# Sparse attention of the prompt: weighting the index heads on TensorE, and a search that opens at mean and deviation

### What does this kernel compute?

```python
dots = einsum('bthd,bsd->bths', iq, ik_all) * (D_IDX ** -0.5)      # 8 index heads of 64
score = einsum('bth,bths->bts', iw * (H_IDX ** -0.5), relu(dots))
score = where(kpos // 64 <= qpos // 64, score, -inf)
sel_score, sel = top_k(score, 256)
logits = einsum('btkgd,btnkd->btkgn', qg, k_sel) * (HEAD_DIM ** -0.5) + rel_bias[t5_bucket(sel_pos - qpos)]
out = einsum('btkgn,btnkd->btkgd', softmax(where(valid, logits, -inf)), v_sel)
```

### What does the change do?

- Queries of the index are loaded so that one stationary operand holds 16 queries of all 8 heads. After the relu, TensorE multiplies eight such blocks of a chunk by a matrix of the weights (32 columns each, four blocks to the four quarters of a bank), which sums over heads; DVE takes the sum from PSUM once and accumulates the row's sum with it. GpSimd builds the matrix per tile from weights that are loaded element by element.
- The search starts from mean and mean absolute deviation of a row (the deviation by one pass of ACT): a centre by the quantile of a normal distribution and a bracket of a set number of deviations, halved eight times, three times on ACT and five on DVE.
- The index work of a tile is laid in the first group of the tile but one before it, and the whole search in the tile before it. The score rows have two buffers instead of three, the relu ten instead of three.
- The exponentials of a row are one activation, no longer two above 1024 keys. The near bias is 224 columns wide instead of 256.

```diff
-STAGES = 6
-BISECT = 2 * STAGES
+BISECT = 8
...
-        NQ, NTB, NR, NPT, LAG, FLAG = 4, 2, 3, 4, 2, 5
+        NQ, NTB, NR, NPT, LAG, FLAG = 4, 2, 10, 4, 2, 5
+        ORDER = [(i, a) for a in two for i in range(4)]
+        QG, SLOT, BEHIND = P // HI, 2 * (P // HI), 2
+        NEAR = 2 * P - 32
+        NORMAL = math.sqrt(math.pi / 2)
...
+        wsel = [sb(f"wsel{i}", [P, 4, 2, SLOT]) for i in two]
...
-        score = [sb(f"score{i}", [P, SEQ]) for i in range(3)]
+        score = [sb(f"score{i}", [P, SEQ]) for i in two]
         work = sb("work", [P, SEQ])
-        signs = sb("signs", [P, SEQ], mybir.dt.bfloat16)
...
-        ON_ACT = range(8)
-        OPEN = ["least", "most"]
+        ON_ACT = range(3)
...
+            return [(0, (t + 1) * P)]
...
+        def reach(t):
+            return max(0.3, 0.8 * (3 / (t + 1)) ** 0.5)
...
-            units = [("index", t, h, c) for h in range(HI) for c in range(len(index_chunks(t)))]
-            if t == indexed[0]:
-                place("qk", units, begin[0], begin[1])
-                place("steps", [(t, s) for s in [*OPEN, *ON_ACT]], begin[1], begin[2])
-            else:
-                first = max(1, 2 * (t - 3))
-                place("qk", units, begin[first] + 2 - (t == indexed[1]), begin[2 * (t - 2)] - 2 + (t == indexed[1]))
-                place("steps", [(t, s) for s in OPEN], begin[2 * (t - 2)], begin[2 * (t - 2)] + 2)
-                place("steps", [(t, s) for s in ON_ACT], begin[2 * (t - 2)] + 2, begin[2 * (t - 1)])
-            place("steps", [(t, s) for s in range(len(ON_ACT), BISECT)], begin[2 * (t - 1)] + 2, begin[2 * (t - 1) + 1])
-            place("steps", [(t, s) for s in LAST], begin[2 * (t - 1) + 1], begin[2 * t] - 1)
+            units = []
+            for c in range(len(index_chunks(t))):
+                for k in range(HI):
+                    units.append(("index", t, c, k))
+                    if c and k == BEHIND - 1:
+                        units.append(("sum", t, c - 1))
+            units.append(("sum", t, len(index_chunks(t)) - 1))
+            ticks[begin[2 * (t - 2)]]["weights"].append(t)
+            place("qk", units, begin[2 * (t - 2)] + (begin[2 * (t - 1)] - begin[2 * (t - 2)]) // 4, begin[2 * (t - 1)] - 1)
+            place("steps", [(t, s) for s in ["mean", "apart", "open", *range(BISECT), *LAST]], begin[2 * (t - 1)], begin[2 * t] - 1)
         ticks[begin[1] + 1]["steps"].append((1, "mask"))
         def group_ended(k):
...
+                        if kind == "index":
+                            for i in range(4):
+                                to = dst.rearrange("p h n -> p (h n)")[:, i * HI * SLOT:(i + 1) * HI * SLOT].rearrange("p (h n) -> p h n", h=HI)
+                                cols = slice(t * P + i * SLOT, t * P + (i + 1) * SLOT)
+                                sp.dma_start(to, d[name][r0:r0 + 4 * P, cols].rearrange("(h p) n -> p h n", p=HD)).then_inc(ev("q_in_index", b), 16)
+                            continue
...
+            for h in range(HI):
+                src = d["iw_s"][0:SEQ, h:h + 1].rearrange("(n j a) h -> a j (n h)", j=QG, a=2)
+                for a in two:
+                    dst = iw[h * QG:(h + 1) * QG, :, :, a].rearrange("p t i -> p (t i)")
+                    sp.dma_start(dst, src[a], allow_slow_non_contiguous=True).then_inc(ev("iw_in"), 16)
...
+            def build_weights(t):
+                if t == indexed[0]:
+                    pool.wait_ge(ev("selq_in"), 16)
+                    pool.wait_ge(ev("cleared"), 1)
+                    pool.wait_ge(ev("iw_in"), 2 * 16 * HI)
+                if t - 2 in indexed:
+                    pool.wait_ge(ev("weighted"), c0_of[t - 1])
+                for a in two:
+                    ins = nc.gpsimd.tensor_tensor(wsel[t % 2][:, :, a, :].rearrange("p i (j b) -> p i j b", b=2)[:, :, :, a],
+                                                  selq[:, :].unsqueeze(1).to_broadcast([P, 4, QG]),
+                                                  iw[:, t, :, a].unsqueeze(2).to_broadcast([P, 4, QG]), ALU.mult)
+                ins.then_inc(ev("weights_built"), 1)
...
+            def weigh_heads(a):
+                _, t, c = a
+                n, w, u = ring[a], index_chunks(t)[c][1], c0_of[t] + c
+                if n >= NQ:
+                    name, value = released[n - NQ]
+                    pe.wait_ge(ev(name), value)
+                pe.wait_ge(ev("weights_built"), indexed.index(t) + 1)
+                pe.wait_ge(ev("relu_out"), HI * (u + 1))
+                for k, (i, half) in enumerate(ORDER):
+                    slot = slice(i * SLOT, (i + 1) * SLOT)
+                    mm = pe.matmul(ps_s[n % NQ][slot, 0:w], wsel[t % 2][:, i, half, :], relu[(HI * u + k) % NR][:, 0:w], start=(half == 0), stop=(half == 1))
+                mm.then_inc(ev("weighted"), 1)
...
+                    i, half = ORDER[k]
+                    own = slice(i * HI * SLOT + half, (i + 1) * HI * SLOT, 2)
+                    of = [q[b][:, :, :].rearrange("p h n -> p (h n)")[:, own] for q in (q_hi["index"], q_lo["index"])]
...
+                    act.wait_ge(ev("weighted"), (r - NR) // HI + 1)
...
+            def sum_apart(t):
+                w = (t + 1) * P
+                act.wait_ge(ev("mean_out"), indexed.index(t) + 1)
+                act.wait_ge(ev("mask_ready"), t)
+                act.activation(work[:, 0:w], score[t % 2][:, 0:w], ACT.Abs, bias=mean[:, :], accum_out=apart[:, :]).then_inc(ev("apart_out"), 1)
...
-            def gather(t, h, c):
+            def take_scores(t, c):
                 c0, w = index_chunks(t)[c]
-                r = index_unit(t, h, c)
-                dve.wait_ge(ev("relu_out"), r + 1)
-                acc, src, wt = score[t % 3][:, c0:c0 + w], relu[r % NR][:, 0:w], iw[:, t, h:h + 1]
-                if h == 0:
-                    if t == indexed[0] and c == 0:
-                        dve.wait_ge(ev("iw_in"), 16)
-                    ins = nc.vector.tensor_scalar(acc, src, wt, None, ALU.mult)
-                else:
-                    dve.wait_ge(ev("relu_used"), index_unit(t, h - 1, c) + 1)
-                    ins = nc.vector.scalar_tensor_tensor(acc, src, wt, acc, ALU.mult, ALU.add)
-                ins.then_inc(ev("relu_used"), 1)
+                u = c0_of[t] + c
+                dve.wait_ge(ev("weighted"), u + 1)
+                nc.vector.tensor_scalar(score[t % 2][:, c0:c0 + w], ps_s[ring["sum", t, c] % NQ][:, 0:w], 1.0, 0.0, ALU.mult, ALU.add,
+                                        accum_out=row_sum[:, c:c + 1]).then_inc(ev("score_out"), 1)
...
-                if step == "least":
-                    dve.wait_ge(ev("relu_used"), i0[t + 1])
-                    link(nc.vector.tensor_reduce(least[:, :], row, AX.X, ALU.min))
-                elif step == "most":
-                    link(nc.vector.tensor_tensor(last, last, adm[:, :], ALU.add))
-                    link(nc.vector.max(out=top[:, :], in_=row))
-                    link(nc.vector.tensor_tensor(span[:, :], top[:, 0:1], least[:, :], ALU.subtract))
-                    link(nc.vector.tensor_scalar(strides[p][:, :], halves[:, :], span[:, :], None, ALU.mult))
-                    nc.vector.tensor_tensor(mid[p][:, :], least[:, :], strides[p][:, 0:1], ALU.add).then_inc(ev("mid_out", p), 1)
+                if step == "mean":
+                    dve.wait_ge(ev("score_out"), c0_of[t + 1])
+                    link(nc.vector.tensor_reduce(mean[:, :], row_sum[:, 0:len(index_chunks(t))], AX.X, ALU.add))
+                    nc.vector.tensor_scalar(mean[:, :], mean[:, :], -1.0 / s, None, ALU.mult).then_inc(ev("mean_out"), 1)
+                elif step == "open":
+                    dve.wait_ge(ev("apart_out"), number + 1)
+                    nc.vector.tensor_tensor(last, last, adm[:, :], ALU.add)
+                    link(nc.vector.tensor_scalar(spread[:, :], apart[:, :], NORMAL / s, None, ALU.mult))
+                    link(nc.vector.tensor_scalar(strides[p][:, :], halves[:, :], spread[:, :], 2 * reach(t), ALU.mult, ALU.mult))
+                    nc.vector.scalar_tensor_tensor(mid[p][:, :], spread[:, :], center[:, t:t + 1], mean[:, :], ALU.mult, ALU.subtract)\
+                      .then_inc(ev("mid_out", p), 1)
...
+                nc.vector.memset(center[0:P // 2, t:t + 1], quantile((KTOP - 8) / (t * P + P // 2)))
+                nc.vector.memset(center[P // 2:P, t:t + 1], quantile((KTOP - 8) / (t * P + P)))
```

More of the change, by code:

```diff
@@ L1 @@
+import math
 import concourse.bass as bass
@@ L871, in prompt_sparse_phase @@
         adm = sb("adm", [P, P])
-        iw = sb("iwr", [P, NT, HI])
-        near = sb("near", [P, HA, 2 * P])
-        near_mask = sb("near_mask", [P, HA, 2 * P])
+        selq = sb("selq", [P, QG])
+        iw = sb("iw_cols", [P, NT, 4, 2])
+        wsel = [sb(f"wsel{i}", [P, 4, 2, SLOT]) for i in two]
+        near = sb("near", [P, HA, NEAR])
+        near_mask = sb("near_mask", [P, HA, NEAR])
```

(127 more changed lines are left out.)

### What did one profiled run look like?

One profiled execution on the slowest core, in us unless ns is written; L12 is line 12 of the kernel. 1 busy time (PEld: TensorE's weight loads), 2 busy tenths in 40 slices (PEclk: granted clock), 3 DMA queues, 4 the chain that ended last, 5 costly groups with the idle time before them and its releaser, 6 DMA issues. The chain is left out here.

```text
span 4471.2 us, 57756 instructions
## 1 busy us (share of the span) xinstructions
PE 3846.1 (86%) x20902; PEld 3169.8 (71%) x20902; DVE 2379.7 (53%) x4698; ACT 1979.3 (44%) x3500; POOL 198.1 (4%) x239
## 2 busy tenths in 40 slices
PE   6999979999567777779578569889999999999998
PEld 6899977777444444445255358688998989989887
DVE  5322237777478888886169223343452534435254
ACT  4111117666477877776344232243342423324243
POOL 0000000000011101010100001100000000000000
PEclk9999989999777888899789789999999999999999
DMA  4345443332321101000497646554454444444454
GB/s 139 100 134 150 135 127 94 85 69 64 93 63 47 54 28 42 23 23 6 69 358 273 160 152 202 177 181 158 134 170 132 151 157 142 163 132 150 146 176 141
DMA packets 454017, 559.05 MB, mean 125 GB/s; under 512 B 94721, under 2 KB 354833, under 8 KB 449469
## 3 DMA queue, kind: packets, MB, share of 16 engines
q1 hardware_dynamic: 437138, 500.72, 37.0%
q0 software_dynamic: 16592, 54.55, 3.9%
HBM read 444.82 MB, written 110.36 MB: 124 GB/s over the span
## 5 line engine op out<-in xcount | busy, mean ns | idle before, releaser
L2379 DVE TENSOR_TENSOR w_lo<-w_raw,w_hi 128x2048 fp32r<-128x2048 f32 x192 | 440.2, 2292 | 643.6 <-ACT w_hi L2344 629.5
L2344 ACT CAST w_hi<-w_raw 128x2048 fp32r<-128x2048 f32 x192 | 365.9, 1906 | 569.1 <-PE ps_y L2329 541.6
L2308 PE MATMUL ps_u<-h_hi,w_hi 128*128 128x384 f32 (+1 forms) x1536 | 505.9, 329 | 49.3 <-DMA h_lo<-h2lo 27.6
L2310 PE MATMUL ps_u<-h_hi,w_lo 128*128 128x384 f32 (+1 forms) x1536 | 503.5, 328 | 0.0
L2309 PE MATMUL ps_u<-h_lo,w_hi 128*128 128x384 f32 (+1 forms) x1536 | 503.4, 328 | 0.0
L2327 PE MATMUL ps_y<-w_hi,hid_hi 128*128 128x512 f32 x1088 | 423.5, 389 | 0.5 <-DVE w_lo L2379 0.4
L2329 PE MATMUL ps_y<-w_hi,hid_lo 128*128 128x512 f32 x1088 | 423.3, 389 | 0.0
L2328 PE MATMUL ps_y<-w_lo,hid_hi 128*128 128x512 f32 x1088 | 423.3, 389 | 0.0
L339 PE MATMUL ps_u<-hT_hi,wi_hi 128*128 128x436 f32 (+1 forms) x920 | 339.6, 369 | 16.7 <-DVE hT_lo L468 13.6
L341 PE MATMUL ps_u<-hT_hi,wi_lo 128*128 128x436 f32 (+1 forms) x920 | 334.0, 363 | 0.0
L340 PE MATMUL ps_u<-hT_lo,wi_hi 128*128 128x436 f32 (+1 forms) x920 | 333.7, 363 | 0.0
(11 more groups left out here) (278 smaller groups left out, 7791.1 us busy)
## 6 DMA issues: line engine op xcount, KB each, us to landing
w_raw<-in_w_up SPq DMA_DIRECT2D x96, 1024.0 KB, 5.6
w_raw<-in_w_down SPq DMA_DIRECT2D x96, 1024.0 KB, 4.9
k_rows_b<-in_cache_b_k SPq DMA_DIRECT2D x32, 1024.0 KB, 11.8
v_rows_b<-in_cache_b_v SPq DMA_DIRECT2D x32, 1024.0 KB, 13.7
part_hi<-o_hi SPq DMA_DIRECT2D x68, 218.0 KB, 2.0
part_lo<-o_lo SPq DMA_DIRECT2D x68, 218.0 KB, 2.2
wi_raw<-in_w_in SPq DMA_DIRECT2D x18, 512.0 KB, 4.2
mx<-mixed SPq DMA_DIRECT2D x17, 512.0 KB, 6.3
```

The lines of the kernel that those rows point to most:

```text
L2308: pe.matmul(out, w_hi[s][:, c], h_hi[:, k, 0:w], start=(k == 0), stop=False)
L2310: mm = pe.matmul(out, w_lo[s][:, c], h_hi[:, k, 0:w], start=False, stop=(k == KD - 1))
L2344: act.copy(w_hi[i % 2][:, :], raw[i % RAW][:, :]).then_inc(ev("w_hi"), 1)
L2379: nc.vector.tensor_tensor(w_lo[i % 2][:, :], raw[i % RAW][:, :], w_hi[i % 2][:, :].bitcast(FP32), ALU.subtract)\
```

### How fast was the old version?

| | |
|---|---|
| time, median of 3 runs | 4472.2 us (4465.02 to 4472.38) |
| profiled execution, span | 4471.2 us |
| busy: PE / DVE / ACT / POOL | 3846.1 / 2379.7 / 1979.3 / 198.1 us |
| DMA packets in all; under 512 B | 454,017; 94,721 |
| phase of the change in the trace | about 1193 to 2142 us |

### What was predicted before the run?

PE was to set the pace with 765 to 815 us, making the phase 850 to 905 us, less perhaps 30 for the clock. The gain of 75 to 130 us, less 35 for transfers, left about 70: 4400 us, 4300 to 4490.

### Did it help?

Run time went down by 1.2%.

The changed kernel takes 4417.6 us (median of 4 runs, 4413.0 to 4421.8) against 4471.7 us (median of 4 as well; the 4472.2 us above is of three): a ratio of 0.9875, 95% interval 0.9859 to 0.9890, or 54 us less. No step of the search's branch for rows that are far off is in the trace.

The account below looks back on a forecast made before the run.

Parts of the forecast that it names:

- DVE falls by about 170 us, ACT by 75 or more: Sparse attention of the prompt: work removed takes DVE down about 170 us to 565, ACT down 75 or more.
- The weighting adds 51 us on PE if four matmuls overlap, 102 if two: Index weighting on PE: 304 plain-fp32 matmuls with 32 rows add 51 us four side by side, 102 if two.
- PE then has 765 to 815 us and sets the pace, at a 90% share; perhaps 30 us back from the clock: Sparse attention phase: PE, busy 92 of 102 us in the last stretch, makes it 850 to 905 us, less perhaps 30.
- The placement had no term: Order of index work and search across tiles: the prediction gave it no cost or gain in its sum.
- Transfers cost 35 us: Loads: 16,384 single weights take about 36 us ahead of index queries, a tile's queries 18 instead of 4.5; 35 off.
- The strongest way to end slower, a fallback to full passes: Search: rows outside the bracket cost DVE 89 us per tile; two such tiles, about 4580 us; slower overall 0.18.

### Why was the prediction right in its direction and high in its size?

The forecast was 4400 us, 72 us less than before; the kernel took 4417.6, 54 us less. The main cause of the gain is the weighted sum of the index heads that left DVE. With the new search and the new placement (a tile's index work two tiles ahead, its whole search one tile ahead) but the weighting still on DVE the kernel took 4506 us; with the weighting on TensorE it takes 4417.6, 88 us less. Idle work of 180 us put back on DVE in the changed kernel made it 4529 us, 112 us more, or 0.62 us for a us of DVE. The 88 us belong to a bundle, with the new loads, ten relu buffers instead of three, joined exponentials and a narrower near bias, whose small parts were not run apart. DVE's busy time carries most of it: at 0.62 the 171 us that DVE lost (741 to 570) are worth 106 us, from which the new matmuls on PE take 42 (68.7 us at 0.61, the price found by issuing them twice), which leaves 64 of the 88, an estimate; the rest is open. The whole is a sum of three, in the order in which they were added: the new search 14 us less, the new placement 49 us more, the weighting with its bundle 88 us less.

- *DVE falls by about 170 us, ACT by 75 or more.* Right, for ACT with 55 us to spare: DVE went from 733 to 570 us, ACT from 692 to 562. The forecast did not turn this into time directly, and rightly so: 163 and 130 us of work removed gave 54.
- *The weighting adds 51 us on PE if four matmuls overlap, 102 if two.* It added 68.7, but the price was read wrongly: the profile lists each plain-fp32 matmul twice (544 records for 272 in the code), so the 304 new ones are 608 records. Counted so, the same reasoning gives 103 us or 207, and that 68.7 falls between 51 and 102 is luck. That more run side by side than with 64 output rows was right. Those with 64 output rows cost 0.31 us a record (166.6 / 544); the 448 new records of the same 512 columns cost 0.13 (56.8 / 448), though one lasts 626 ns, so four to five are under way at a time:

```profile
L1141 PE MATMUL ps_s_sp<-relu_sp,wsel_sp 128*32 128x512 f32 x448 | 56.8, 626 | 6.3 <-DVE cmax_sp L1316 4.1 <-ACT relu_sp L1236 2.2
```

The Trainium skill says in "TensorEngine Tiling (Array Packing)", section "Theoretical Speedup", that a small dimension of 64 gives up to 2x and one of 32 up to 4x. The trace agrees in kind: at equal width the ratio of the two groups is 2.4, somewhat above the 2 that lies between those two limits, and what makes up the difference is not shown.
- *PE then has 765 to 815 us and sets the pace, at a 90% share; perhaps 30 us back from the clock.* PE had 719 us. All other PE work shrank by 63 us, while the granted clock rose from 0.85 to 0.90 and PE's busy share from 75 to 80%. In proportion to the clock, 713 us would become 674, so the clock accounts for about 40 of the 63 us, an estimate, and the rest is open. The share came to 80% over the phase and 87% between 1400 and 1945 us, not 90%. PE is not the only pace: doubling the weighting, 62.8 us more on PE, made the kernel 38.5 us slower, 0.61 for a us, and a us on DVE costs as much, 0.62. The forecast phase was 850 to 905 us, less 30 for the clock and with 35 more for transfers, so 855 to 910; the measured one is 897. That it fits is partly luck: PE's time was put 46 to 96 us too high, its share ten points too high, and the next step was left out.
- *The placement had no term.* This is the step that failed: the forecast put the new order of the work at nothing. With the weighting still on DVE it cost 49 us, as DVE and ACT did the same work (738 and 741 us, 583 and 584 us) in 48 us more of phase. The first tile became 21 us shorter and the other fifteen together 70 us longer. Before, the index work of a tile, ACT's part of its search and DVE's part lay in three successive tiles; now the first has three quarters of a tile and the whole search one tile. A long search fits this order badly: with the old one of twelve halvings the changed kernel takes 4577 us, 160 more, though 149 us of idle ACT work cost it only 37. What the order costs with the weighting on TensorE was not run.
- *Transfers cost 35 us, since the weights as single elements keep the DMA engines busy for 36 us, at 35 ns a piece, ahead of the first index queries.* There is a cost, but it was priced by the wrong thing. Of 53,153 packets between 1193 and 1300 us each took 930 / 53,153 us = 17.5 ns of a DMA engine, not 35 (54.3% of 16 engines over 107 us). The times point to the queue, which issues one load after another. The DMA view of the changed kernel, and the issuing of the weights on SP's queue:

```profile
q1 hardware_dynamic: 53153, 10.44, 54.3%
...
1193.08 14.08 SPq L1065 DMA_DIRECT2D iw_cols_sp<-iw_s  x16
```

The sixteen loads of the weights take 14.1 us to issue, and the sixteen of the first index queries behind them 10.7 us, where eight took 5.2: 19.6 us more together. The last of them is issued by 1223.9 us, and the first index block starts at 1225.8. PE in the changed kernel, at its first two tiles of index work, and then at the first one in the kernel with the same placement and the weighting on DVE, which has neither:

```profile
1225.76 0.66 PE L1167 MATMUL ps_s_sp<-k_index_sp,q_hi_index_sp 128*128 128x384 f32 x1 [27.28 <-issue]
...
1250.97 0.76 PE L1167 MATMUL ps_s_sp<-k_index_sp,q_hi_index_sp 128*128 128x512 f32 x1 [11.01 <-issue]
```

```profile
1210.25 0.66 PE L1111 MATMUL ps_s_sp<-k_index_sp,q_hi_index_sp 128*128 128x384 f32 x1 [9.44 <-issue]
```

PE waits 27.3 us instead of 9.4, and tile 0 ends at 1260.0 us instead of 1239.5. So the loads cost about 20 us, in the first tile; since the weighting differs too and no run took the loads away alone, this is an estimate. Against the kernel before, where tile 0 ends at 1258.0, the cost is hidden, as the new placement shortened that tile by 21 us. The wait is not among those of the later tiles. The Trainium skill's "DMA: Bandwidth & Descriptors", section "Specifications", asks for 512 B or more per transfer for the full rate. The trace agrees in direction only: an index-query transfer of 64 KB in 128 B pieces lands in 2.4 us, one of 128 KB in 512 B pieces took 3.0, and landing times of single transfers do not give a rate.
- *The strongest way to end slower, a fallback to full passes,* did not occur: no such pass is in the trace.

### What carries over to other kernels?

Where three in-order engines are each busy for three quarters of a phase, price each of them: put added work that nobody waits for on one at a time and read us per us (here 0.62 for idle work on DVE, 0.61 for matmuls issued twice on PE, 0.25 for idle work on ACT) before deciding which to relieve. A change of several parts should be split by running them added one after another, since their worth depends on what is there already: the shorter search was worth 14 us in the kernel before, where the search had two tiles of room, and 160 us in the changed kernel, where it has one tile and the weighting lies on TensorE. When steps that hand a value between two engines are moved closer together, the placement needs a term of its own in the sum, even if no work is added. Loads that stand in front of others in a queue need a term for the time to issue them: here sixteen small ones took 14.1 us.

### What did the runs show of the hardware?

Plain-fp32 matmuls of 512 columns with 32 output rows in the four quarters of one bank took 0.13 us per record, against 0.31 for 64 rows in two halves, both with 128 contraction rows. The granted clock of the changed kernel was 0.95, 0.92 and 1.00 in the stretches 1400 to 1600, 1600 to 1800 and 1800 to 1945 us, with PE busy for 85, 87 and 91% of them; before, it was 0.84, 0.89 and 0.89, at 76, 78 and 77%. With idle work on DVE in the changed kernel the clock of the whole phase fell from 0.90 to 0.87, and the same matmuls kept PE busy for 758 us instead of 719. Transfers of 1024 single elements landed in 4.1 to 4.9 us each; the queue issued sixteen of them in 14.1 us, 0.88 us each, against 0.67 us for each index-query load of 64 KB.
